# Turning x, B, y and the attention heads by transposing DMAs instead of TensorE, with a wider bank ring at the start

**Trace summary.** How to read it: one execution, slowest core, us unless ns; L and a number is a source line. 1 busy time by engine, 2 the same in 40 slices (tenths; PEclk the granted TensorE clock), 3 DMA queues, 4 the chain that set the end, 5 groups by cost and what they waited for, 6 DMA issues and landing times.

```text
span 4093.7 us, 76408 instructions; the slowest of 8 cores (4081.1 to 4093.7 us)
## 1 busy us (share of the span) xinstructions
PE 3786.6 (92%) x23600; PEld 1931.8 (47%) x23600; DVE 2264.7 (55%) x4376; ACT 1823.8 (45%) x4442; POOL 608.7 (15%) x956
## 2 busy tenths in 40 slices
PE   5879989999999999999999988877999998999987
PEld 3435545545545545545545533433444444444443
DVE  4655646646736646646746636463646556464641
ACT  3545636636525636626636524242334344343421
POOL 2322222212102212212112110011000000000000
PEclk9889999999999999999999998989999999999998
DMA  9887898576586486485494596999786867769576
GB/s 201 183 199 195 194 247 259 174 247 215 165 284 208 141 282 203 138 294 195 141 319 163 160 298 176 302 213 244 237 286 195 291 207 247 252 207 295 179 255 216
DMA packets 262166, 911.64 MB, mean 223 GB/s; under 512 B 33072, under 2 KB 43440, under 8 KB 261744
## 3 DMA queue, kind: packets, MB, share of 16 engines
q1 hardware_dynamic: 244736, 845.06, 62.3%
q0 software_dynamic: 17040, 61.71, 10.0%
HBM read 839.90 MB, written 129.50 MB: 237 GB/s over the span
## 4 chain that ended last, share of the span: by engine, by line
PE 76%; DMA 9%; DVE 6%; issue 4%; ACT 2%; POOL 1%; SPq 0%; DVEq 0%; ACTq 0%; POOLq 0%
PE ps L401 31%; PE ps L423 24%; PE ps L473 5%; PE ps L485 5%; DMA sb_wA<-wbf 2%; DMA sb_wB<-wbf 2%; DMA sb_hbuf<-h 2%; PE ps L514 1%; PE ps L387 1%; DMA sb_hbuf<-x 1%; PE ps L498 1%; PE ps L539 1%; PE ps L604 1%; DVE sb_hbuf L1052 1%; PE ps L570 1%
## 5 line engine op out<-in xcount | busy, mean ns | idle before, releaser
L423 PE MATMUL ps<-sb_wB,sb_aT 128*128 128x512 bf16 x4096 | 951.2, 384 | 41.8 <-DVE sb_hbuf L1052 16.6
L401 PE MATMUL ps<-sb_uTB,sb_wB 128*128 128x512 bf16 x4096 | 960.7, 386 | 24.1 <-DVE sb_hbuf L1052 23.6
L401 PE MATMUL ps<-sb_uTA,sb_wA 128*128 128x512 bf16 x2688 | 635.1, 387 | 25.5 <-DVE sb_hbuf L1052 15.5
L423 PEld LDWEIGHTS ps<-sb_wB,sb_aT 128*128 128x128 bf16 x4096 | 391.5, 99 | 507.1 <-issue 87.6
L401 PEld LDWEIGHTS ps<-sb_uTB,sb_wB 128*128 128x128 bf16 x4096 | 389.9, 99 | 474.0 <-issue 72.8
L1351 DVE TENSOR_TENSOR sb_aT<-sb_rl,ps 128x512 bf16<-128x512 bf16 x512 | 342.8, 684 | 285.6 <-ACT sb_rl L980 284.4
L1045 DVE SCALAR_TENSOR_TENSOR ps<-ps,sb_rsp,sb_wpost 128x512 f32<-128x512 f32 x256 | 180.8, 752 | 539.1 <-POOL sb_rsp L1398 538.8
L401 PEld LDWEIGHTS ps<-sb_uTA,sb_wA 128*128 128x128 bf16 x2688 | 259.7, 99 | 337.5 <-issue 68.1
L980 ACT ACTIVATE sb_rl<-ps 128x512 bf16<-128x512 f32 x512 | 298.5, 600 | 242.9 <-PE ps L401 191.1
L896 ACT ACTIVATE arena<-ps,sb_negm 128x128 bf16<-128x128 f32 x512 | 181.3, 366 | 456.9 <-DVE sb_esk L1240 449.1
L423 PE MATMUL ps<-sb_wA,arena 128*128 128x512 bf16 x1536 | 355.1, 383 | 14.5 <-DMA sb_wA<-wstream 5.4
(11 more groups left out here) (142 smaller groups left out, 4644.2 us busy)
## 6 DMA issues: line engine op xcount, KB each, us to landing
sb_wB<-wbf SPq DMA_DIRECT2D x704, 512.0 KB, 5.1
sb_wA<-wbf SPq DMA_DIRECT2D x446, 512.0 KB, 5.6
sb_hbuf<-h SPq DMA_DIRECT2D x128, 512.0 KB, 7.9
h<-sb_hbuf SPq DMA_DIRECT2D x96, 512.0 KB, 8.5
sb_hbuf<-x SPq DMA_DIRECT2D x64, 512.0 KB, 7.6
sb_wB<-wstream POOLq DMA_DIRECT2D x64, 512.0 KB, 10.0
wbf<-sb_wB SPq DMA_DIRECT2D x64, 512.0 KB, 9.4
sb_wA<-wstream POOLq DMA_DIRECT2D x50, 512.0 KB, 11.2
```

The source lines that it names most:

```text
L401: m = e.matmul(bk, w3[:, f, j * 128:(j + 1) * 128], uT[:, f, :], start=(f == 0), stop=(f == 7))
L423: m = e.matmul(bk[c, half], src[:, f, c * 128:(c + 1) * 128], w3[:, kk, half * 512:(half + 1) * 512], start=(f == 0 and not extra), stop=( ...
```

**Old kernel.**

| quantity | before |
|---|---|
| median of 3 runs | 4099.9 us (4092.16 to 4594.94) |
| profiled execution | 4095.74 us, span 4093.7 us |
| PE busy | 3786.6 us (92%), 23600 matmuls |
| DVE busy | 2264.7 us (55%) |
| ACT busy | 1823.8 us (45%) |
| POOL busy | 608.7 us (15%) |
| DMA moved | 911.64 MB, mean 223 GB/s |
| granted TensorE clock, mean of a core | 0.971 to 0.974 |
| chain that ended last | PE 76%, DMA 9%, DVE 6%, issue 4%, ACT 2% |

**Computes.**

```python
D_MODEL, BATCH, SEQ, DEPTH = 1024, 8, 4096, 2       # layer 0: SSD, layer 1: attention
for i in range(DEPTH):
    u = rms_norm(h, mix_pre_norm[i])
    mix = ssd_mixer(u, ...) if i % 2 == 0 else swa_sink_attention(u, ...)
    h = h + rms_norm(mix, mix_post_norm[i])
    f = sqrelu_mlp(rms_norm(h, ffn_pre_norm[i]), mlp_w_up[i], mlp_w_down[i])
    h = h + rms_norm(f, ffn_post_norm[i])

def ssd_mixer(...):            # 8 groups of 4 heads of 64, state 128, chunks of 128 rows
    z, xbc, dt = split(u @ w_in)
    xs, B, C = split(silu(conv4(xbc) + conv_b))
    # in each chunk, a = dt * A, cum = cumsum(a):
    decay = exp(where(causal, cum_t - cum_s, -inf))
    y_intra = einsum(C B^T, decay, dt, x)
    y_inter = (C state) * exp(cum)
    state = state * exp(cum_end) + einsum(B, dt * exp(cum_end - cum), x)
    y = (y_intra + y_inter + d_skip * x) * silu(z)
    return (group_rms_norm(y) * norm_w) @ w_out

def swa_sink_attention(...):   # 16 query heads, 4 key heads, window 128, a sink logit per head
    probs = exp(scores - m) / (sum + exp(sink - m))
    return (probs @ v) @ w_o + b_o
```

**Modification.** Lane A takes its banks in turn from all eight until the first B step of `RUNS`. Three sets of TensorE transposes go away, with the copies from PSUM that followed them: x and B after the convolution (12 per group), y after its norm (8 per group), the heads (8 per 128 rows). In their place SyncE issues DMAs with `transpose=True` from SBUF to SBUF: 3 of 128 x 512 for x and B, 4 of 128 x 256 for y in each of the 64 groups, and 4 of 128 x 1024 for the heads in each of the 8 attention items. The norm weight of the SSD, which ScalarE applied while it copied y out of PSUM, is now a multiplication of `ynT` in place on VectorE. The decay product contracts over all 128 rows of `lhsG` and `rhsG` (before: 46 rows, alternating between partitions 0 and 64 from group to group), and the rows above 46 hold zeros; the loads for the next group wait until the product of this one is done. The intra-chunk product waits once for all four `MT`. `RUNS` is another order of nearly the same number of steps.

```diff
...
@@ -148,10 +147,11 @@
         self.turn = {"A": 0, "B": 0}
+        self.alone = True
         self.freed = {}
...
     def take(self, E, ring, job, freed_by):
-        ring_banks = {"A": (0, 1, 2, 3), "B": (4, 5, 6, 7)}[ring]
+        ring_banks = range(8) if self.alone else {"A": (0, 1, 2, 3), "B": (4, 5, 6, 7)}[ring]
         b = ring_banks[self.turn[ring] % len(ring_banks)]
@@ -436,7 +438,8 @@
                     else:
-                        E.wait_ge(at_set, (item, NCH - 1))
+                        E.wait_ge(at_in[0], (item, 2))
+                        E.wait_ge(at_in[1], (item, 3))
                         E.wait_ge(bo_set, "bo3")
@@ -489,15 +492,6 @@
                 for p in range(2):
-                    job = ("tr", t, g, p)
-                    bk = ps.take(E, "A", job, (xb_dve if p else xb_act, (t, g, p))).bitcast(BF16)
-                    E.wait_ge(xc_set, (t, g, 2))
-                    for cc in range(2):
-                        c = 2 * p + cc
-                        for j in range(3):
-                            m = e.transpose(bk[:, cc * 384 + j * 128:cc * 384 + (j + 1) * 128],
-                                            xcB[:, j, c * 128:(c + 1) * 128], ident_b)
-                    pe.inc(m, job)
                     yield
@@ -508,11 +502,9 @@
                 E.wait_ge(cs_in[g % 2], (t, g))
-                p0 = 64 * (g % 2)
                 for j in range(4):
                     bk = ps.take(E, "A", ("R", t, g, j), (e_set, (t, g, j)))
-                    m = e.matmul(bk, lhsG[p0:p0 + KR, j * 128:(j + 1) * 128], rhsG[p0:p0 + KR, j * T:(j + 1) * T],
-                                 start=True, stop=True)
+                    m = e.matmul(bk, lhsG[:, j * 128:(j + 1) * 128], rhsG[:, j * T:(j + 1) * T], start=True, stop=True)
                     pe.inc(m, ("R", t, g, j))
@@ -530,10 +522,10 @@
                     E.wait_ge(di_in, (t, g))
+                    E.wait_ge(mt_set, (t, g, 3))
                     for cc in range(2):
...
                         for j in range(4):
-                            E.wait_ge(mt_set, (t, g, j))
                             js = slice(j * 64, (j + 1) * 64)
@@ -563,13 +555,6 @@
                     yield 300
-                bk = ps.take(E, "A", ("yt", t, g), (yt_set, (t, g, 1))).bitcast(BF16)
-                for jj in range(2):
-                    for c in range(NCH):
-                        E.wait_ge(yn_set, (t, g, c))
-                        m = e.transpose(bk[:, jj * 512 + c * 128:jj * 512 + (c + 1) * 128],
-                                        yg[:, c, jj * 128:(jj + 1) * 128], ident_b)
-                pe.inc(m, ("yt", t, g))
                 yield
@@ -622,7 +607,6 @@
                     if gi % 4 == 1 and gi > 4:
-                        heads_out(k, c - 1)
                         yield 500
@@ -635,15 +619,7 @@
                 yield 2000
-                heads_out(k, 3)
                 yield 500
-
-            def heads_out(k, c):
-                bk = ps.take(E, "A", ("at", k, c), (at_set, (k, c))).bitcast(BF16)
-                E.wait_ge(ao_set, (k, 4 * c + 3))
-                for f in range(8):
-                    m = e.transpose(bk[:, f * 128:(f + 1) * 128], ao[c % 2][:, f * 128:(f + 1) * 128], ident_b)
-                pe.inc(m, ("at", k, c))
@@ -796,6 +772,8 @@
                         E.wait_ge(pe, ("yi", t, g - 2, 1) if g >= 2 else ("yi", t - 1, g + 6, 1))
+                    if j == 0 and (g or t):
+                        E.wait_ge(xb_in, (t, g - 1) if g else (t - 1, 7))
                     col = PC_CONVB + 4 * g + j
@@ -808,14 +786,6 @@
                 for p in range(2):
-                    if p == 0:
-                        E.wait_ge(pe, ("tr", t, g, p))
-                        if g or t:
-                            E.wait_ge(xdt_set, (t, g - 1, 1) if g else (t - 1, 7, 1))
-                            E.wait_ge(pe, ("ya", t, g - 1, 1) if g else ("ya", t - 1, 7, 1))
-                        tb = ps.ap(("tr", t, g, p)).bitcast(BF16)
-                        xb_act.inc(e.activation(xbt[:, 0:2, :], tb[:, 0:768].rearrange("p (c f) -> p c f", c=2), AF.Copy),
-                                   (t, g, p))
                     yield
@@ -856,14 +826,6 @@
                 yield
-                E.wait_ge(pe, ("yt", t, g))
-                if g == 0 and t:
-                    E.wait_ge(pe, ("o", "A", t - 1, 1))
-                tb = ps.ap(("yt", t, g)).bitcast(BF16)
-                for jj in range(2):
-                    col = PC_SNW + 2 * g + jj
-                    yt_set.inc(e.activation(ynT[:, 2 * g + jj, :], tb[:, jj * 512:(jj + 1) * 512], AF.Identity,
-                                            scale=pcols[:, col:col + 1]), (t, g, jj))
                 yield
@@ -898,13 +860,6 @@
-            def heads_out(k, c):
-                E.wait_ge(pe, ("at", k, c))
-                if k > NT:
-                    E.wait_ge(pe, ("o", "A", k - 1, 1))
-                tb = ps.ap(("at", k, c)).bitcast(BF16)
-                at_set.inc(e.activation(aoT[:, :, c * 128:(c + 1) * 128], tb.rearrange("p (f t) -> p f t", f=8), AF.Copy), (k, c))
-
             def groups(k):
@@ -914,11 +869,9 @@
                     if gi % 4 == 1 and gi > 4:
-                        heads_out(k, gi // 4 - 1)
-                        yield
-                    yield
-                yield
-                heads_out(k, 3)
+                        yield
+                    yield
+                yield
                 yield
@@ -1026,7 +979,9 @@
                 def pair(pr):
-                    for _ in range(nu):
+                    for i in range(nu):
+                        if i == 2 and pr == 0 and lane == "A" and item < NT:
+                            yt_scale(item, 7)
                         yield
@@ -1089,13 +1044,6 @@
                 for p in range(2):
-                    if p == 1:
-                        E.wait_ge(pe, ("tr", t, g, p))
-                        if g or t:
-                            E.wait_ge(xdt_set, prev + (1,))
-                            E.wait_ge(pe, ("ya",) + prev + (1,))
-                        tb = ps.ap(("tr", t, g, p)).bitcast(BF16)
-                        xb_dve.inc(e.tensor_copy(xbt[:, 2:4, :], tb[:, 0:768].rearrange("p (c f) -> p c f", c=2)), (t, g, p))
                     yield
@@ -1111,6 +1059,13 @@
                     yield
+
+            def yt_scale(t, g):
+                E.wait_ge(yt_in, (t, g))
+                for jj in range(2):
+                    col = PC_SNW + 2 * g + jj
+                    yt_set.inc(e.tensor_scalar(ynT[:, 2 * g + jj, :], ynT[:, 2 * g + jj, :], pcols[:, col:col + 1], None, ALU.mult),
+                               (t, g, jj))
@@ -1146,7 +1101,7 @@
                     if g or t:
-                        E.wait_ge(pe, ("yt",) + prev)
+                        E.wait_ge(yt_in, prev)
                     yg_set.inc(e.tensor_tensor(yg[:, 2 * p:2 * p + 2, :], yi[p].rearrange("p (c f) -> p c f", c=2),
@@ -1155,6 +1110,8 @@
                 yield
+                if g:
+                    yt_scale(t, g - 1)
                 decayed(0)
@@ -1260,6 +1217,8 @@
                     E.wait_ge(rden_set, (k, gi))
+                    if gi % 4 == 0 and (gi >= 8 or k > NT):
+                        E.wait_ge(at_in[gi // 4 % 2], (k, gi // 4 - 2) if gi >= 8 else (k - 1, gi // 4 + 2))
                     o = ao[gi // 4 % 2][:, gi % 4 * 256:gi % 4 * 256 + 256].rearrange("p (h d) -> p h d", h=4)
@@ -1409,7 +1368,7 @@
                 for p in range(2):
-                    E.wait_ge(xb_dve if p else xb_act, (t, g, p))
+                    E.wait_ge(xb_in, (t, g))
                     E.wait_ge(tk_dve, (t, "w"))
@@ -1590,26 +1548,37 @@
                     E.wait_ge(cs_out, t)
-                if g >= 2 or t:
-                    E.wait_ge(pe, ("R", t, g - 2, 3) if g >= 2 else ("R", t - 1, g + 6, 3))
-                cs_in[g % 2].inc(e.dma_start(out=lhsG[p0:p0 + 12, :],
+                if g or t:
+                    E.wait_ge(pe, ("R", t, g - 1, 3) if g else ("R", t - 1, 7, 3))
+                cs_in[g % 2].inc(e.dma_start(out=lhsG[0:12, :],
                                              in_=cl_d[par].rearrange("i c h s -> (i c) (h s)")[:, 512 * g:512 * g + 512]),
                                  (t, g, "l"), 16)
-                cs_in[g % 2].inc(e.dma_start(out=rhsG[p0 + 12:p0 + 15, :],
+                cs_in[g % 2].inc(e.dma_start(out=rhsG[12:15, :],
                                              in_=cr_d[par].rearrange("i h s -> i (h s)")[:, 4 * T * g:4 * T * g + 4 * T]),
...
                     E.wait_ge(pe, ("ya", t, g - 1, 1) if g else ("ya", t - 1, 7, 1))
+                    E.wait_ge(xdt_set, (t, g - 1, 1) if g else (t - 1, 7, 1))
+                for j in range(3):
+                    E.wait_ge(xc_set, (t, g, j))
+                    xb_in.inc(e.dma_start(out=xbt[:, :, j * 128:(j + 1) * 128], in_=xcB[:, j, :], transpose=True), (t, g), 16)
                 E.wait_ge(di_cast, 0)
...
```

(86 more changed lines are left out.)

**Estimate beforehand.** The prediction took TensorE, busy 92% of the span, to set the end. It summed 4100 - 119 - 5 + 20 = 3976, plus 20 for turned tiles, to about 3996 us, range 3940 to 4130.

**After the run.** Slower: a run takes 2.0% more time than it did.

The changed kernel takes 4184.64 us (median of five executions, 4170.23 to 4485.16), the kernel before 4100.29 us. The ratio is 1.0196, 95% interval 1.0176 to 1.0215: 2% slower, with the interval on both sides of 2%.

What follows compares the result with a forecast made beforehand.

Steps and rivals of the forecast that it cites:

- idle time and banks: On TensorE, 5 us were to be won from idle time before the removed transposes and from eight banks at the start.
- 119 us leave TensorE: Three groups of transposes, 56.7 + 42.6 + 20.0 = 119.3 us in TensorE's stream, were to be saved.
- 20 us of waits for turned tiles: TensorE was to wait 20 us more for turned x, B and y, and for the heads in attention.
- Late weights, 20 us in the first 600 us: Weights were to come late in the first 600 us, costing 20 us; elsewhere five buffers hide some 6 us of delay.
- Room on the DMA engines: 50 MB of added transposes take 3.7% of the span, 15% at four times; fits mid-kernel, not in the first 600 us.
- Decay product over 128 rows at no cost: On TensorE, the decay product streams the same 512 columns with 128 rows as with 46, so priced at zero.
- banks worth a few us: Eight banks at the start can win a few us; the first 200 us hold 57 us without a matmul.
- The way to the other side, 4180 us: 480 transposes each hold SyncE's queue 5 us or more, delaying weights; TensorE waits grow 200 us; slower by over 2%: 0.17.

**Why the prediction was wrong.**

The forecast was 3996 us: of 4100 us, 119 us of transposes leave a TensorE that is nearly always busy, 5 us come from idle time and banks, 20 us are lost to late weights and 20 us to late turned tiles. These terms add up to 4016 us, not 3996: one of the two 20 us was lost in the adding. The kernel took 4184.64 us, 169 us more than the terms give.

The main cause: the transposing DMAs deliver x, B, y and the heads so late, in the middle of a chain of dependent work, that TensorE's waits grew by 158 us (289.9 to 447.9), more than the 119 us of transposes that left it. x with B, and y with the heads, each cost more than the TensorE time that they free; y and the heads were not parted from each other. With only y and the heads by DMA, in the order of steps of the kernel before, the time was 1.0213 of before, with x and B as well 1.041, with nothing by DMA 0.997. The new order of steps gives back about 2 of these 4% (1.0196 in place of 1.041), so the change as made ends 2% slower. In the new order x and B alone cost 1.3% (1.0196 against 1.0066 with them back on TensorE).

- **119 us leave TensorE: right as a count, wrong as a gain.** 1536 transposes went, and putting the 768 of x and B back added 56.3 us of busy time, as their 56.7 us of the profile before say. Yet the busy time fell by 68.7 us only, since the matmuls that stayed cost 50.6 us more while the mean granted clock fell from 0.971 to 0.953. The clock is lower where TensorE stands more: 0.83 over the first 200 us, where it was busy 113 us, against 0.91 and 143 us before. That the waits lower the clock was argued from this, not tested by a run of its own.
- **20 us of waits for turned tiles: this is the step that failed.** The term rested on no measured time, and it was far too small: of the 158 us by which TensorE's waits grew, 101.5 us are waits for GpSimd's products of x, 18.8 us waits of the projections and 30.1 us waits behind the state. The state product alone waited 103.2 us for GpSimd, which waited for turned x and B (1.7 us for that line before), and the projections waited 18.8 us for turned tiles. With x and B turned by TensorE again, the first fell to 13.8 us and the kernel took 1.0066 of before. The late y is not seen as a DMA wait of TensorE: with y and the heads alone by DMA in the old order, VectorE stood 89.6 us for y between two updates of the state, and one wait of TensorE for the state was 32.9 us, against 0.7 us with nothing by DMA. In the changed kernel VectorE stood 28.2 us for y. That the 30.1 us behind the state come from y and not from x and B is likely, not shown by a run of its own: all waits of TensorE for the state and its bf16 copies were 50.9 us in the changed kernel and still 57.7 us with x and B back on TensorE, and in the old order they rose from 12.3 to 85.2 us when y and the heads went to DMAs.
- **Late weights, 20 us in the first 600 us: near in size, by luck.** Over the whole span the waits of TensorE for weights rose from 29.9 us (13.6 + 5.7 + 5.4 + 5.2) to 45.0 us (18.8 + 10.3 + 8.5 + 3.9 + 3.5). In the first 600 us, where the term was placed, they did not rise: 5.4 us before, 4.4 us (3.9 + 0.5) after.
- **Room on the DMA engines: right, and misleading.** Four times the price per byte was allowed for, or 15% of the span; measured are 403 us of the dynamic queue, 9.8% of the span before (70.6% of 4183.1 less 62.3% of 4093.7). There was room on average. The forecast did say that it would not fit in the first 600 us, but it charged this to the weights, while the turned tiles paid it: 78.5 of the 103.2 us fall in the first 288 us. A transpose of x or B that lands in 4.2 us in the middle of the kernel lands in 11.5 us there, where the engines are full of new weights, and there TensorE has the least other work: the first matmul of lane B's MLP starts at 388 us, and until then it has lane A alone. The mean share answered whether the traffic fits, not when one tile arrives.
- **Decay product over 128 rows at no cost, banks worth a few us: right.** Both, with one wait in place of four, without any DMA transpose, took 0.997 of before, some 12 us less; the parts were not separated. A matmul of the decay product took 386 ns over 46 rows and 387 ns over 128.
- **The way to the other side, 4180 us: its time came true and its mechanism did not.** It wanted each transpose to hold SyncE's queue for 5 us and the weights to come late, so that the near match with 4184.64 us is luck. An issue holds SyncE for 1.24 us in the median, and the waits for weights grew by 15 us.

Copying x and B by DMA without turning them took 1.0103 of before, against 1.0196 with the turn. So the turn itself is about half of the kernel's loss, within wide intervals (1.0057 to 1.0149 for the copy); and even the copy was not measured faster than the kernel that turned x and B on TensorE, with 57 us more work there (1.0066, the intervals overlap).

The Trainium skill, "Advanced Engine Details and Errata", section "X-Bar Transpose (TRN2)", says that transposing DMAs are as fast as regular ones. Here, with small tiles beside other traffic, the measurement differs and decides: 25 MB of turned x and B took the engines 182 us, the same bytes copied in the same pieces 134 us, and the issue took 1.22 us against 0.62. The Trainium skill, "VectorE: DVE Perf Modes", section "Rules for kernel authors", advises TensorE for a 128x128 transpose where PSUM can take the result, and the DMA path otherwise; these runs agree for this kernel, with x and B back on TensorE 1.3% faster than through the DMAs.

Open is what became of the 21 us won at the start by turning x and B on TensorE in the first item alone: in the profiled execution they were gone at the end, but the ratio, 1.0169 with an interval from 1.0114 to 1.0223, can't tell. Open too is the new order with nothing by DMA: it wasn't measured, so it isn't known whether that order would win anything by itself.
